# A mixture of experts in blocks of 32 tokens, four to the width of the stationary side, instead of 64 in two

## The chip, the core and the metric

The program runs on one core of one Trainium2 chip, in one launch. The metric is the device time in microseconds. Before the change it is 2938.89 us, the median of three runs (2938.15 to 2939.89).

Engines are named as the profile names them: PE is the matrix engine, PEld its loads of the stationary operand, DVE the vector engine, ACT the scalar engine, POOL the general engine, SP the engine that issues most transfers. A q behind a name (SPq, POOLq) is the engine's sequencer.

## The reference, cut to what matters

The model is two blocks over 256 tokens of width 1024. The change touches only its last stage, a mixture of 32 experts in which each token goes to four:

```python
logits = (ht @ w_router + b_router)
top_val, top_idx = lax.top_k(logits, TOP_K)          # TOP_K = 4 of N_EXPERTS = 32
gates = jax.nn.softmax(top_val, axis=-1)
...
def expert_block(args):
    xblk, e = args
    hg = xblk @ w_gu[e] + b_gu[e]                    # 1024 -> 2 * 1024
    x_glu, x_lin = hg[:, :D_FF], hg[:, D_FF:]
    x_glu = jnp.minimum(x_glu, SWIGLU_LIMIT)
    x_lin = jnp.clip(x_lin, -SWIGLU_LIMIT, SWIGLU_LIMIT)
    act = x_glu * jax.nn.sigmoid(SWIGLU_ALPHA * x_glu) * (x_lin + 1.0)
    return act @ w_down[e] + b_down[e]               # 1024 -> 1024
```

The outputs are added up per token with the gates as weights. All is float32. How many of the 1024 pairs of token and expert fall to each expert depends on the data. The reference's router on its own inputs gives, for experts 0 to 31:

```
10 67 38 48 32  5 12 22 27 21 41 52 50 50 48 39
51 23 70 24 33  8  3 14 12 12 43 70 31 10 24 34
```

## The kernel before, in words

**Blocks.** The routing is computed on the chip. The tokens of an expert are cut into blocks of CAP = 64, and the loop over blocks (`Fori(0, n)` on PE, ACT and DVE, with n read from a register) runs in the order of the experts. By the counts above three experts (1, 18, 27) have more than 64 tokens and so two blocks, the other 29 have one: 35 blocks.

**Weights.** An expert's weights are twelve pieces of 1 MB: pieces 0 to 7 are the gate and up matrix (piece k holds rows 128k to 128k+127 and all 2048 columns), 8 to 11 the down matrix. There are twelve places for them (`wring`), one for each piece, so just one expert is in the chip, and a place is filled again with the next expert's piece when its last reader is through. SP does this in a fixed order, expert by expert and piece by piece: for expert e it reads from a table (`lasts`) which block is the last one of expert e-1, and before piece r it waits until PE has counted that block's piece r as read (`w_free`, lines 434 to 438). An expert's blocks all read the same twelve pieces; the blocks before the last one release nothing to SP.

**POOL as the go-between.** POOL waits for each piece's landing and counts it on to PE (`w_here`, line 2053). Between two blocks it reads the next block's expert from a cell that DVE writes, and only then goes on (lines 2046 to 2050).

**One block on PE**, in the order of its queue (lines 967 to 1007):

- the bias of gate and up (line 974), then for each of 8 pieces four matmuls (line 980): the block's 64 tokens are the stationary side, 512 columns of weights stream past it. Two column groups of the array are used, 64 columns each: group 0 writes partitions 0 to 63 of a PSUM bank, group 1 partitions 64 to 127. Bank 0 gets the gate half, bank 1 the up half;
- the scatter of the block before (line 961): its outputs are added, weighted by the gates, to all 256 tokens in PSUM;
- the gather of the next block's tokens by a one-hot matmul (line 892);
- transposes of the activation (line 993), of the gates' one-hot (line 997) and of the gathered rows (line 899);
- the down projection (line 1006): per piece four matmuls.

A float32 matmul of the program is two records in the trace, so 4 matmuls on each of 8 pieces are x64 there.

**DVE and ACT** compute the activation between the up and the down matmuls: DVE clips the gate (line 1995) and the up half (1997), ACT takes the sigmoid (1307), DVE multiplies (1999, 2002), PE transposes, DVE copies the result back (2005). ACT copies the gathered rows, the one-hot and the block's output out of PSUM (1309 to 1315).

The lines above are those of the kernel before, as in its profile.

Of the kernel before, what the change touches and what calls it, by code (L numbers as in the profile page):

```python
# [57 lines left out]
CAP = 64  # L58
# [57 lines left out]
def build(nc, d):  # L116
# [7 lines left out]
    with ExitStack() as ctx:  # L124
# [50 lines left out]
        def V8(name):  # L175
# [98 lines left out]
        nth = region(11936, BLOCKS)  # L274
        rs = region(11984, BLOCKS)
        sel = region(12032, BLOCKS)
        rankB = region(12080, TT, BLOCKS)
        blocks = region(12176, 1).bitcast(I32)
        cell = region(12177, 1).bitcast(I32)
        experts_of = region(12184, 64).bitcast(I32)  # L280
        lasts = region(12248, E2).bitcast(I32)
# [5 lines left out]
        xg = region(15104, 512)  # L287
        Y = region(16384, 512)
        SGT = region(16896, T)
        SG = region(17152, TT, 2, CAP)  # L290
        xgT = region(17408, 4, 2, CAP)
        actT = region(17920, 4, P)
# [51 lines left out]
        gate_up_done, gate_taken, gather_done, x_taken, S_ready, SG_ready, E_ready = [sem(f"moe_{n}") for n in (  # L344
            "gate_up", "gate_taken", "gather_done", "x_taken", "onehot", "gates_onehot", "bias_onehot")]
# [100 lines left out]
        def _(pe):  # L446
# [442 lines left out]
            def gather():  # L889
                for t in range(TT):  # L890
                    for c in range(2):
                        mm = pe.matmul(psum[CAP * c:CAP * (c + 1), 2, :], S[:, t, :], hs[:, t, c * 512:(c + 1) * 512],  # L892
                                       start=(t == 0), stop=(t == TT - 1), skip_group_check=True)
                mm.then_inc(gather_done, 1)

            def turn_rows(i):
                pe.wait_ge(xg_taken, i)
                for b in range(4):
                    mm = pe.transpose(psum[:, 3, b * P:(b + 1) * P], xg[:, b * P:(b + 1) * P], ident)
# [47 lines left out]
            pe.matmul(psum[:, 2, 432:432 + BLOCKS], ident4[0:E2].rearrange("p a b -> p (a b)"), sel[0:E2, :],  # L947
# [9 lines left out]
            def scatter(stop):  # L957
                for t in range(TT):
                    for c in range(2):
                        r = slice(CAP * c, CAP * (c + 1))  # L960
# [6 lines left out]
            with pe.Fori(0, n) as i:  # L967
# [23 lines left out]
                pe.wait_ge(act_ready, i + 1)  # L991
                for c in range(4):
                    mm = pe.transpose(psum[:, 0, c * P:(c + 1) * P], act_sb[:, c * P:(c + 1) * P], ident)
                mm.then_inc(turn_done, 1)
# [3 lines left out]
                mm.then_inc(sgt_done, 1)  # L998
                turn_rows(i + 2)
                for j in range(4):  # L1000
# [3 lines left out]
                    for f in range(2):  # L1004
                        for c in range(2):
                            mm = pe.matmul(psum[CAP * c:CAP * (c + 1), 2, :], actT[:, j, f * CAP:(f + 1) * CAP],  # L1006
                                           wring[8 + j][:, (2 * f + c) * 512:(2 * f + c + 1) * 512],
                                           start=(j + f == 0), stop=(j + f == 4), skip_group_check=True)
# [6 lines left out]
        def _(act):  # L1015
# [280 lines left out]
            act.activation(xg, psum[:, 2, :], ACT.Copy).then_inc(xg_taken, 1)  # L1296
# [5 lines left out]
            act.activation(xgT.rearrange("p a b c -> p (a b c)"), psum[:, 3, :], ACT.Copy).then_inc(x_taken, 1)  # L1302
            act.wait_ge(cell_ready, 1)
            n = act.value_load(blocks[0:1, 0:1], min_val=E2, max_val=BLOCKS - 1)
            with act.Fori(0, n) as i:
                act.wait_ge(gate_taken, i + 1)
                act.activation(sig, g1, ACT.Sigmoid, scale=1.702).then_inc(sig_ready, 1)  # L1307
                act.wait_ge(gather_done, i + 2)
                act.activation(xg, psum[:, 2, :], ACT.Copy).then_inc(xg_taken, 1)
# [3 lines left out]
                act.activation(xgT.rearrange("p a b c -> p (a b c)"), psum[:, 3, :], ACT.Copy).then_inc(x_taken, 1)  # L1313
# [10 lines left out]
        def _(dve):  # L1324
# [574 lines left out]
            for r in (G4, Y, SGT, region(12184, 64), E, tk4):  # L1899
# [72 lines left out]
            dve.tensor_copy(sel4[:, 0:BLOCKS], psum[:, 2, 432:432 + BLOCKS])  # L1972
# [7 lines left out]
            with dve.Fori(0, n) as i:  # L1980
# [7 lines left out]
                for t in range(TT):  # L1988
                    j = dve.tensor_scalar(SG[:, t], iota[:, 0:CAP].unsqueeze(1).to_broadcast([P, 2, CAP]),
# [9 lines left out]
                dve.scalar_tensor_tensor(lin, lin, 1.0, g1, ALU.add, ALU.mult)  # L1999
                dve.drain()  # L2000
                dve.wait_ge(sig_ready, i + 1)
                dve.tensor_tensor(act_sb, lin, sig, ALU.mult).then_inc(act_ready, 1)
# [112 lines left out]
```

## Time and profile before

| what | value |
|---|---|
| time, median of three runs | 2938.89 us |
| span of the profiled execution | 2936.7 us, 1.5 to 3.2 us under the three runs |
| PE, share of the span busy | 89% |
| DMA over the span | 1049.9 MB, mean 358 GB/s |
| experts' pieces loaded | 256 + 128 = 384 = 32 experts x 12, 1024 KB each |
| first gate and up matmul of block 0 | 1935.4 us |
| last matmul of the last block's down projection | 2924.0 us |

How to read it: the stage of the experts is the last third of the program, from 1935 us to the end. The page's shares are averages over stages with other limits; what holds for the stage is read from windows of it. "busy" for PE is the time in which any matmul is under way. The clock of PE is given as the share granted of its full speed: 1.00 is 2.4 GHz, 0.50 is 1.2 GHz, and in between a stretch had some of both. The time of a record (592 ns for 512 columns) is from its start to its end, while the next ones already run, so the pace is read from the starts, or from a group's time and its count.

### The profile page before, as it was taken

To read this page: it belongs to the slowest core of one execution; us is meant where nothing else is said; L and a number is where in the kernel's file an instruction comes from. 1 tells how busy PE (TensorE), PEld (TensorE's weight loads), DVE (VectorE), ACT (ScalarE), POOL (GpSimd) and SP (SyncE) were. 2 spreads that over 40 slices of the span, in tenths; PEclk is the share of its full clock that TensorE was granted. 3 is DMA by queue.
4 is the path that set the end of the run, shared out by engine and by line. 5 is a ranking of instruction groups with operands and counts; after the bars stand their busy time and mean duration, and the time that the engine had idled before them with its cause. 6 is when DMAs were issued, how large, how long until landed. Compare 5 with 4: busy or idle time off the path is not lost.

```text
span 2936.7 us, 28686 instructions
## 1 busy us (share of the span) xinstructions
PE 2611.4 (89%) x9706; PEld 1214.0 (41%) x9706; DVE 1370.9 (47%) x3397; ACT 619.3 (21%) x1242; POOL 490.4 (17%) x526
## 2 busy tenths in 40 slices
PE   8988788887899988778887899899999999999998
PEld 7753333333366653333333366543333232333333
DVE  5747767776525747777776542431111111111111
ACT  3122212232125122222232121211111111111111
POOL 0124333343200124333333200000000000000000
PEclk9999988999999999999999999889999999999999
DMA  5699999999864699999999843448999999899897
GB/s 218 265 421 418 421 421 421 419 418 421 339 242 158 252 408 414 421 422 421 421 422 421 335 146 119 184 175 358 422 422 422 422 422 422 352 422 422 373 404 296
DMA packets 145293, 1049.90 MB, mean 358 GB/s; under 512 B 16272, under 2 KB 16528, under 8 KB 17968
## 3 DMA queue, kind: packets, MB, share of 16 engines
q0 software_dynamic: 74064, 537.56, 44.1%
q1 hardware_dynamic: 70560, 509.12, 42.5%
q10 hardware_dynamic: 576, 2.13, 0.2%
q8 instruction: 41, 0.67, 0.1%
q14 instruction: 52, 0.43, 0.0%
HBM read 1047.69 MB, written 1.05 MB: 357 GB/s over the span
## 4 chain that ended last, share of the span: by engine, by line
PE 53%; DMA 37%; DVE 5%; ACT 2%; issue 1%; DVEq 1%; another core or an unknown queue 1%; SPq 0%; POOLq 0%
DMA uv_more<-in_peer_uv,rows_of 20%; PE psum L570 14%; DMA big<-in_moe 13%; PE psum L980 11%; PE psum L467 7%; PE psum L1006 5%; PE psum L482 5%; DMA big<-in_peer_uv,rows_of 4%; PE psum L892 1%; PE psum L961 1%; DVE uv_more L1613 1%; PE psum L674 1%; PE psum L587 1%; PE psum L974 1%; DVE big L1613 1%
## 5 line engine op out<-in xcount | busy, mean ns | idle before, releaser
L570 PE MATMUL psum<-big,gdiag 128*128 128x512 f32 x1880 | 909.6, 640 | 228.7 <-ACT gdiag L1089 228.5
L1613 DVE CUSTOM_DVE_ANT_0 big<-psum,big 128x1024 f32<-128x1024 f32 x470 | 574.5, 1224 | 278.5 <-DMA big<-in_peer_uv,rows_of 271.9
L570 PEld LDWEIGHTS psum<-big,gdiag 128*128 128x128 f32 x1880 | 374.2, 204 | 755.1 <-issue 438.9
L2031 POOL DMA_INDIRECT big<-in_peer_uv,rows_of x470 | 445.7, 948 | 1143.1 <-PE psum L570 761.4
L980 PE MATMUL psum<-big 128*64 128x512 f32 x2240 | 500.7, 596 | 23.9 <-POOLq L2053 23.2
L1995 DVE TENSOR_SCALAR big<-psum 128x512 f32<-128x512 f32 x35 | 24.2, 692 | 664.2 <-PE psum L980 664.2
L980 PEld LDWEIGHTS psum<-big 128*64 128x64 f32 x2240 | 152.7, 137 | 370.1 <-issue 273.0
L1006 PE MATMUL psum<-ring,big 128*64 128x512 f32 x1120 | 248.0, 594 | 3.7
L467 PE MATMUL psum<-big,ring 128*128 128x256 f32 x1088 | 241.0, 381 | 1.0 <-DVE big L1375 0.9
L467 PEld LDWEIGHTS psum<-big,ring 128*128 128x128 f32 x1088 | 206.1, 191 | 33.9 <-issue 4.8
L1083 ACT ACTIVATE gelu<-dots,rstd 128x4 f32<-128x4 f32 (+1 forms) x134 | 39.8, 297 | 837.5 <-DVE dots L1613 837.5
L1089 ACT ACTIVATE gdiag<-small,gated 128x128 f32<-128x128 f32 x512 | 164.2, 390 | 50.8 <-DVE gated L1628 50.5
L482 PE MATMUL psum<-ring,big 128*128 128x512 f32 x352 | 156.3, 601 | 2.7 <-DVE big L1452 1.4
L1006 PEld LDWEIGHTS psum<-ring,big 128*64 128x64 f32 x1120 | 92.5, 137 | 136.7 <-issue 132.1
L1307 ACT ACTIVATE big<-big 128x512 f32<-128x512 f32 x35 | 22.0, 630 | 488.6 <-DVE big L1995 488.6
L482 PEld LDWEIGHTS psum<-ring,big 128*128 128x128 f32 x352 | 66.8, 192 | 84.5 <-issue 79.6
L570 PE MATMUL psum<-uv_more,gdiag 128*128 128x512 f32 x168 | 78.9, 592 | 0.0
L1628 DVE SCALAR_TENSOR_TENSOR gated<-gelu,gsum,gexp 128x4 f32<-128x4 f32 (+1 forms) x134 | 29.5, 220 | 92.4 <-ACT gelu L1083 90.5
L961 PE MATMUL psum<-big 64*128 64x512 f32 x288 | 71.5, 615 | 0.7 <-ACT big L1315 0.7
L892 PE MATMUL psum<-big 128*64 128x512 f32 x288 | 71.5, 618 | 0.0
L1315 ACT ACTIVATE big<-psum 128x512 f32<-128x512 f32 x35 | 20.9, 597 | 230.9 <-PE psum L1006 230.9
L1613 DVE CUSTOM_DVE_ANT_0 uv_more<-psum,uv_more 128x1024 f32<-128x1024 f32 x42 | 51.4, 1225 | 25.4 <-DMA uv_more<-in_peer_uv,rows_of 24.9
(385 smaller groups left out, 1955.4 us busy)
## 6 DMA issues: line engine op xcount, KB each, us to landing
big<-in_moe SPq DMA_DIRECT2D x256, 1024.0 KB, 20.1
ring<-in_moe SPq DMA_DIRECT2D x128, 1024.0 KB, 18.9
big<-in_ada SPq DMA_DIRECT2D x24, 1024.0 KB, 11.9
ring<-in_peer_wq SPq DMA_DIRECT2D x16, 1024.0 KB, 10.5
ring<-in_mix_in SPq DMA_DIRECT2D x14, 1024.0 KB, 7.3
ring<-in_a_in SPq DMA_DIRECT2D x8, 1024.0 KB, 9.3
ring<-in_ple_gate SPq DMA_DIRECT2D x8, 1024.0 KB, 8.8
ring<-in_kv SPq DMA_DIRECT2D x8, 1024.0 KB, 8.6
```

The lines of the kernel that those rows point to most:

```text
L467: mm = pe.matmul(psum[:, (m + t) % 3, f * T:(f + 1) * T], w[:, k, c:c + P], rhs[:, k, :], start=(k == 0), stop=(k == KC - 1))
L482: mm = pe.matmul(psum[:, (m + t) % 3, :], lhs[:, k, t * P:(t + 1) * P], w[:, k, :], start=(k == 0), stop=(k == KC - 1))
L570: mm = pe.matmul(psum[:, OUT_BANK[t] + c, :], gdiag[:, n % DIAGS, :], uv[(PICKS * l + n) % ROWS][:, D + c * 512:D + (c + 1) * 512], start= ...
L892: mm = pe.matmul(psum[CAP * c:CAP * (c + 1), 2, :], S[:, t, :], hs[:, t, c * 512:(c + 1) * 512], start=(t == 0), stop=(t == TT - 1), skip_ ...
L961: mm = pe.matmul(psum[:, 4 + 2 * t + c, :], SGT[r, t * P:(t + 1) * P], Y[r, :], start=False, stop=stop, skip_group_check=True)
L980: mm = pe.matmul(psum[CAP * c:CAP * (c + 1), b, :], xgT[:, k % 4, k // 4, :], wring[k][:, (2 * b + c) * 512:(2 * b + c + 1) * 512], start= ...
L1006: mm = pe.matmul(psum[CAP * c:CAP * (c + 1), 2, :], actT[:, j, f * CAP:(f + 1) * CAP], wring[8 + j][:, (2 * f + c) * 512:(2 * f + c + 1) * ...
L1083: act.activation(gelu[:, cols], dots[:, cols], ACT.Gelu_apprx_tanh, scale=rstd[:, t:t + 1]).then_inc(gelu_ready, 1)
L1089: act.activation(gdiag[:, n % DIAGS, :], ident, ACT.Copy, scale=gated[:, n:n + 1]).then_inc(gdiag_ready, 1)
L1613: j = dve.tensor_tensor_reduce(out=u, in0=x, in1=u, scale=1.0, scalar=0.0, op0=ALU.mult, op1=ALU.add, accum_out=dots[:, n:n + 1])
L1628: dve.scalar_tensor_tensor(gated[:, cols], gelu[:, cols], total, gexp[:, cols], ALU.mult, ALU.mult).then_inc(gated_act, 1)
L2031: pool.indirect_dma_start(uv[g % ROWS], None, table, bass.IndirectOffsetOnAxis(rows_of[:, n:n + 1], 0)).then_inc(uv_loaded[g % ROWS], 16)
```

## The change

The block becomes 32 tokens (`CAP = 32`), and the stationary side is split into `GROUPS = P // CAP` = 4 column groups of 32. By the counts above an expert now has one block (17 experts), two (12: experts 2, 3, 10 to 16, 20, 26, 31) or three (1, 18, 27): 50 blocks instead of 35. Group g of the gate and up matmul takes columns 512g to 512g+511 of a piece, so gate and up come to lie in one bank, gate in partitions 0 to 63 and up in 64 to 127. The activation works on 64 partitions of 512 columns instead of 128. The gather writes 256 columns per group, and xg, xgT and actT have half their size. The bias moves behind the eight pieces, and with it the count of piece 7 as read; DVE now starts on the gate half only then. The transposes of the gates' one-hot come before the wait for the activation, those of the activation last. SP's and POOL's code is the same.

```diff
-CAP = 64
+CAP = 32
+GROUPS = P // CAP
...
             def gather():
                 for t in range(TT):
-                    for c in range(2):
-                        mm = pe.matmul(psum[CAP * c:CAP * (c + 1), 2, :], S[:, t, :], hs[:, t, c * 512:(c + 1) * 512],
+                    for c in range(GROUPS):
+                        mm = pe.matmul(psum[CAP * c:CAP * (c + 1), 2, 0:T], S[:, t, :], hs[:, t, c * T:(c + 1) * T],
...
-                for b in range(2):
-                    for c in range(2):
-                        r = slice(E2 * (2 * b + c), E2 * (2 * b + c + 1))
-                        pe.matmul(psum[CAP * c:CAP * (c + 1), b, :], E[r, :], bgu[r, :],
-                                  start=True, stop=False, skip_group_check=True)
                 for k in range(KC):
                     pe.wait_ge(w_here, i * HALVES + (k + 1))
-                    for b in range(2):
-                        for c in range(2):
-                            mm = pe.matmul(psum[CAP * c:CAP * (c + 1), b, :], xgT[:, k % 4, k // 4, :],
-                                           wring[k][:, (2 * b + c) * 512:(2 * b + c + 1) * 512],
-                                           start=False, stop=(k == KC - 1), skip_group_check=True)
-                        if b == 0 and k == KC - 1:
-                            mm.then_inc(gate_up_done, 1)
-                    mm.then_inc(w_free, 1)
+                    for g in range(GROUPS):
+                        mm = pe.matmul(psum[CAP * g:CAP * (g + 1), 0, :], xgT[:, k % 2, k // 2, :],
+                                       wring[k][:, g * 512:(g + 1) * 512],
+                                       start=(k == 0), stop=False, skip_group_check=True)
+                    if k < KC - 1:
+                        mm.then_inc(w_free, 1)
+                for g in range(GROUPS):
+                    r = slice(E2 * g, E2 * (g + 1))
+                    mm = pe.matmul(psum[CAP * g:CAP * (g + 1), 0, :], E[r, :], bgu[r, :],
+                                   start=False, stop=True, skip_group_check=True)
+                mm.then_inc(w_free, 1)
...
-                            mm = pe.matmul(psum[CAP * c:CAP * (c + 1), 2, :], actT[:, j, f * CAP:(f + 1) * CAP],
+                            g = 2 * c + f
+                            mm = pe.matmul(psum[CAP * g:CAP * (g + 1), 2, :], actT[:, j, f, :],
...
-                dve.wait_ge(gate_up_done, i + 1)
-                dve.tensor_scalar(g1, psum[:, 0, :], 7.0, None, ALU.min).then_inc(gate_taken, 1)
+                half = slice(0, 2 * CAP)
                 dve.wait_ge(w_free, i * HALVES + KC)
-                dve.tensor_scalar(lin, psum[:, 1, :], 7.0, -7.0, ALU.min, ALU.max)
+                dve.tensor_scalar(g1[half], psum[half, 0, :], 7.0, None, ALU.min).then_inc(gate_taken, 1)
+                dve.tensor_scalar(lin[half], psum[2 * CAP:4 * CAP, 0, :], 7.0, -7.0, ALU.min, ALU.max)
```

How the instructions stand on PE from the last piece of gate and up to the first of down, before (in these rows a matmul is one of the program's, and the size is what it writes, partitions x columns; psum is PSUM, big and ring are the SBUF arrays that hold weights, tokens and one-hots, small holds the identity):

```order
L980 MATMUL psum<-big 64x512 x4
L961 MATMUL psum<-big 128x512 x4
L892 MATMUL psum<-big 64x512 x4
L993 MATMUL psum<-small,big 128x128 x4
L997 MATMUL psum<-small,big 128x128 x2
L897 REGISTER_ALU
L899 MATMUL psum<-small,big 128x128 x4
L1001 REGISTER_ALU
L1006 MATMUL psum<-ring,big 64x512 x4
```

and the same place now (line numbers of the changed kernel):

```order
L976 MATMUL psum<-big 32x512 x4
L983 MATMUL psum<-big 32x512 x4
L963 MATMUL psum<-big 128x512 x4
L894 MATMUL psum<-big 32x256 x8
L993 MATMUL psum<-small,big 128x128 x2
L899 REGISTER_ALU
L901 MATMUL psum<-small,big 128x128 x2
L998 MATMUL psum<-small,big 128x64 x4
L1002 REGISTER_ALU
L1008 MATMUL psum<-ring,big 32x512 x4
```

The bias (L983) stands behind the pieces, the gather is eight matmuls of 256 columns, and the four transposes of the activation (L998, half the width) now stand directly ahead of the down projection, which needs their copy.

On DVE, from the end of gate and up to the end of the block, before (names in brackets are semaphores; moe_expert_taken is what POOL counts when it has read the next expert):

```order
L1995 TENSOR_SCALAR big<-psum 128x512 [waits moe_gate_up]
L1996 ISA
L1997 TENSOR_SCALAR big<-psum 128x512 [waits moe_w_free]
L1999 SCALAR_TENSOR_TENSOR big<-big 128x512
L2002 TENSOR_TENSOR big<-big 128x512 [waits moe_sigmoid]
L2003 ISA
L2003 COPY big<-big 128x64
L2005 COPY big<-psum 128x512 [waits moe_act_turned]
L2007 ISA [waits moe_expert_taken]
```

and now:

```order
L1997 ISA
L1998 TENSOR_SCALAR big<-psum 64x512 [waits moe_w_free]
L1999 TENSOR_SCALAR big<-psum 64x512
L2001 SCALAR_TENSOR_TENSOR big<-big 64x512
L2004 TENSOR_TENSOR big<-big 64x512 [waits moe_sigmoid]
L2005 ISA
L2005 COPY big<-big 128x32
L2007 COPY big<-psum 128x256 [waits moe_act_turned]
L2009 ISA [waits moe_expert_taken]
```

Both clips wait for the same count now, piece 7 and the bias; the four steps keep their 512 columns on half the partitions, and only the copy back is half as long.

## Rows read from the trace of the kernel before

**Rows 1.** The page: shares of the last chain; one costly group, count behind the x.

```profile
PE 53%; DMA 37%; DVE 5%; ACT 2%; issue 1%; DVEq 1%; another core or an unknown queue 1%; SPq 0%; POOLq 0%
...
L1995 DVE TENSOR_SCALAR big<-psum 128x512 f32<-128x512 f32 x35 | 24.2, 692 | 664.2 <-PE psum L980 664.2
```

**Rows 2.** Windows: stretch, its length, engines' busy us, PE's clock, DMA share, GB/s.

```profile
1935.40:1991.00 55.60, 55.39 (x270) 19.64 (x268) 9.11 (x22) 8.18 (x12) 0.00 (x0) 1.00 0.55 227
2207.00:2494.00 287.00, 268.15 (x1244) 87.13 (x1239) 42.12 (x101) 38.70 (x56) 0.00 (x0) 1.00 1.01 422
2504.00:2514.00 10.00, 10.00 (x52) 3.39 (x50) 1.08 (x5) 1.88 (x2) 0.00 (x0) 1.00 0.14 39
```

**Rows 3.** Timeline of SP's issues of pieces: start us, us, what, count.

```profile
1937.37 12.34 SPq L438 DMA_DIRECT2D big<-in_moe  x8
...
1991.84 12.34 SPq L438 DMA_DIRECT2D big<-in_moe  x8
...
2477.97 1.82 SPq L438 DMA_DIRECT2D ring<-in_moe  x1
...
2511.41 12.35 SPq L438 DMA_DIRECT2D big<-in_moe  x8
...
2790.71 12.34 SPq L438 DMA_DIRECT2D big<-in_moe  x8
```

**Rows 4.** Issue to landing, us, of the pieces issued at 1991.84, 1939.08 and 2477.97.

```profile
big<-in_moe SPq DMA_DIRECT2D x1, 1024.0 KB, 4.8
...
big<-in_moe SPq DMA_DIRECT2D x1, 1024.0 KB, 7.1
...
ring<-in_moe SPq DMA_DIRECT2D x1, 1024.0 KB, 26.1
```

**Rows 5.** Timeline of PE over one block at its own pace.

```profile
1988.84 1.09 PE L974 MATMUL psum<-big 32*64 32x512 f32 x8
1989.86 13.95 PE L980 MATMUL psum<-big 128*64 128x512 f32 x64
2003.74 1.99 PE L961 MATMUL psum<-big 64*128 64x512 f32 x8
2005.66 1.94 PE L892 MATMUL psum<-big 128*64 128x512 f32 x8
...
2009.07 7.09 PE L1006 MATMUL psum<-ring,big 128*64 128x512 f32 x32
2016.08 1.09 PE L974 MATMUL psum<-big 32*64 32x512 f32 x8
```

**Rows 6.** Timeline of PE where it waits for pieces, in brackets idle time before.

```profile
2489.23 1.94 PE L980 MATMUL psum<-big 128*64 128x512 f32 x8 [0.54 <-POOLq L2053]
2491.73 1.94 PE L980 MATMUL psum<-big 128*64 128x512 f32 x8 [0.56 <-POOLq L2053]
```

**Rows 7.** Timeline of PE and PEld in a stage with four column groups of 32.

```profile
828.31 3.64 PE L519 MATMUL psum<-big,cond 128*32 128x512 f32 x32
...
828.76 0.13 PEld L519 LDWEIGHTS psum<-big,cond 128*32 128x32 f32 x4 [0.30 <-issue]
```

**Rows 8.** Timeline of DVE in block 0 and at the end of expert 18's first block.

```profile
1948.53 0.69 DVE L1995 TENSOR_SCALAR big<-psum 128x512 f32<-128x512 f32 x1 [13.64 <-PE psum L980]
...
1950.92 0.69 DVE L2002 TENSOR_TENSOR big<-big 128x512 f32<-128x512 f32 x1
...
2505.42 0.14 DVE L2007 COPY big<-big 1x1 int32 x1 [4.17 <-POOLq L2050]
```

**Rows 9.** Windows ahead of the stage, and PE's gather there.

```profile
1902.00:1911.00 9.00, 3.29 (x17) 2.35 (x16) 6.87 (x13) 5.17 (x13) 0.00 (x0) 0.83 0.60 234
1911.00:1935.00 24.00, 21.16 (x103) 14.10 (x101) 14.56 (x64) 3.48 (x8) 0.00 (x0) 0.57 0.00 0
...
1924.84 3.68 PE L892 MATMUL psum<-big 128*64 128x512 f32 x8
```

**Rows 10.** Timeline of PE: the last block's down projection.

```profile
2916.88 7.09 PE L1006 MATMUL psum<-ring,big 128*64 128x512 f32 x32
```

More of the change, by code:

```diff
@@ L273, in build @@
         nb = region(11888, BLOCKS)
[L274 to L281, printed above, removed]
+        nth = region(11952, BLOCKS)
+        rs = region(12016, BLOCKS)
+        sel = region(12080, BLOCKS)
+        blocks = region(12144, 1).bitcast(I32)
+        cell = region(12145, 1).bitcast(I32)
+        lasts = region(12152, E2).bitcast(I32)
+        rankB = region(15616, TT, BLOCKS)
+        experts_zero = region(15744, BLOCKS + 16)
+        experts_of = experts_zero.bitcast(I32)
         S = region(14144, TT, CAP)
@@ L286, in build @@
         sel4 = region(14976, BLOCKS + 16)
-        xg = region(15104, 512)
+        xg = region(15104, D // GROUPS)
         Y = region(16384, 512)
         SGT = region(16896, T)
-        SG = region(17152, TT, 2, CAP)
-        xgT = region(17408, 4, 2, CAP)
-        actT = region(17920, 4, P)
+        SG = region(17152, TT, GROUPS, CAP)
+        xgT = region(17408, 2, GROUPS, CAP)
+        actT = region(17920, 4, 2, CAP)
         g1 = region(18432, 512)
@@ L343, in build @@
             "nblocks", "starts", "selection", "table")]
-        gate_up_done, gate_taken, gather_done, x_taken, S_ready, SG_ready, E_ready = [sem(f"moe_{n}") for n in (
-            "gate_up", "gate_taken", "gather_done", "x_taken", "onehot", "gates_onehot", "bias_onehot")]
+        gate_taken, gather_done, x_taken, S_ready, SG_ready, E_ready = [sem(f"moe_{n}") for n in (
+            "gate_taken", "gather_done", "x_taken", "onehot", "gates_onehot", "bias_onehot")]
         turn_done, actT_taken, sgt_done, sgt_taken, out_taken, moe_done = [sem(f"moe_{n}") for n in (
@@ L897, in turn_rows @@
                 pe.wait_ge(xg_taken, i)
-                for b in range(4):
+                for b in range(2):
                     mm = pe.transpose(psum[:, 3, b * P:(b + 1) * P], xg[:, b * P:(b + 1) * P], ident)
@@ L990, in _ @@
                 gather()
[L991 to L994, printed above, removed]
                 pe.wait_ge(SG_ready, i + 1)
@@ L998, in _ @@
                 mm.then_inc(sgt_done, 1)
+                pe.wait_ge(act_ready, i + 1)
                 turn_rows(i + 2)
+                for j in range(4):
+                    mm = pe.transpose(psum[:, 0, 2 * CAP * j:2 * CAP * (j + 1)], act_sb[0:2 * CAP, j * P:(j + 1) * P],
+                                      ident[0:2 * CAP, 0:2 * CAP])
+                mm.then_inc(turn_done, 1)
                 for j in range(4):
@@ L1005, in _ @@
                         for c in range(2):
-                            mm = pe.matmul(psum[CAP * c:CAP * (c + 1), 2, :], actT[:, j, f * CAP:(f + 1) * CAP],
+                            g = 2 * c + f
+                            mm = pe.matmul(psum[CAP * g:CAP * (g + 1), 2, :], actT[:, j, f, :],
                                            wring[8 + j][:, (2 * f + c) * 512:(2 * f + c + 1) * 512],
-                                           start=(j + f == 0), stop=(j + f == 4), skip_group_check=True)
+                                           start=(j == 0), stop=(j == 3), skip_group_check=True)
                     mm.then_inc(w_free, 1)
@@ L1295, in _ @@
             act.wait_ge(gather_done, 1)
-            act.activation(xg, psum[:, 2, :], ACT.Copy).then_inc(xg_taken, 1)
+            act.activation(xg, psum[:, 2, 0:T], ACT.Copy).then_inc(xg_taken, 1)
             act.wait_ge(gT_done, 1)
@@ L1306, in _ @@
                 act.wait_ge(gate_taken, i + 1)
[L1307 removed]
+                act.activation(sig[0:2 * CAP], g1[0:2 * CAP], ACT.Sigmoid, scale=1.702).then_inc(sig_ready, 1)
                 act.wait_ge(gather_done, i + 2)
[L1309 removed]
+                act.activation(xg, psum[:, 2, 0:T], ACT.Copy).then_inc(xg_taken, 1)
                 act.wait_ge(sgt_done, i + 1)
@@ L1898, in _ @@
                 dve.tensor_tensor(hs[:, t, :], hs[:, t, :], row_s, ALU.add)
-            for r in (G4, Y, SGT, region(12184, 64), E, tk4):
+            for r in (G4, Y, SGT, experts_zero, E, tk4):
                 dve.memset(r, 3.0e38 if r is tk4 else 0.0)
```

18 lines of the change are left out of this document (9 added, 9 removed).

## The prediction

> **What bounds the kernel now.** I read the page's chain of waits first: over the program PE ends 53% of it and DMA 37% [rows 1], which does not say how the experts' stage stands. So I read windows of that stage, then SP's issues, then PE block by block. Between 2207 and 2494 us the transfers run at a DMA share of 1.01 and 422 GB/s, at PE's full clock [rows 2]. An expert's twelve pieces are 12 x 1.0486 MB, which at 422 GB/s is 29.82 us, 2.485 us a piece. Where PE waits, its groups of eight start 2.50 us apart, with 0.56 us idle [rows 6]: there DMA is the bound. Where PE has its pieces, a block goes from bias to bias in 2016.08 - 1988.84 = 27.24 us [rows 5]. So the two are close: 29.82 us of transfer per expert against 27.24 us of PE per block.
>
> The third thing to see is SP standing still. It issues expert 1's first piece at 1937.37 and expert 2's only at 1991.84, expert 18's last at 2477.97 and expert 19's first at 2511.41 [rows 3]. Those are the experts with two blocks: the first block frees no place, so nothing can be fetched until the second begins to read. The transfers then dry up, to a share of 0.14 between 2504 and 2514 us and 0.55 between 1935 and 1991 [rows 2]. This happens with three experts now. The group of line 1995 ran 35 times [rows 1], which is the number of blocks that the token counts give for 64.
>
> **What the change does to this.** It removes nothing from the transfers: 31 experts x 29.82 = 924.4 us still have to pass after block 0 has begun. It makes a block cheaper on PE, where most blocks were no longer the bound, and it raises the experts with more than one block from 3 to 15, three of them with three. So I make the sum along the transfers.
>
> *A block on PE.* In the one stage that already has four column groups of 32, 32 records of 512 columns took 3.64 us, and PEld brings four stationary sides every 0.43 us [rows 7]: 0.107 us a record, against 13.88 / 64 = 0.217 now [rows 5]. Pieces: 64 x 0.107 = 6.9 us instead of 13.9. Bias: eight records as now, 1.0 us [rows 5]. Then the way through DVE: the last record ends about 0.5 us after its successor could have started (592 ns against the pace), and the four steps took 1950.92 + 0.69 - 1948.53 = 3.1 us [rows 8], their columns unchanged; 3.6 us. Scatter 1.9 and gather (16 records of 256 columns in four groups, half of the 1.9 of now) 0.95 us [rows 5] lie beside that chain and no longer quite cover it, since the gate half no longer gets its head start. Behind it come the transposes, about 0.6 us, and DVE's copy back, which nothing on PE covers any more: at half the columns between 0.35 us and the 0.69 us of a full step [rows 8], with the hand-overs about 0.7. That is 4.9 us from bias to down. Down: 32 x 0.107 = 3.4 us. Together 6.9 + 1.0 + 4.9 + 3.4 = 16.2 us. Bounds: 15 if the chain hid fully, 20 if the small-column records don't overlap.
>
> The Trainium skill ("TensorE: Matmul & The Clock Gate", section "Measured speedup vs the span model") has 2.38 times for three column groups of 32. Scaled to four that is an estimate of 3.2 times, 0.135 us a record and a block of some 18.9 us, which would add about 10 us to the total. I go by the row, which is this kernel's own and shows four.
>
> *Experts with one block:* 16.2 us of PE against 29.82 us of transfer. Every place is free long before its piece is due. Gain on PE 11 us a block, worth nothing: what is late is the piece.
>
> *Experts with two blocks or three* (experts 1 to 30: eleven and three; expert 31 is in the tail). Their first block runs at the pace of the landings. Say its last piece lands at t. POOL must finish its count, read the next expert and count on; at expert 18 the piece landed at 2477.97 + 26.1 = 2504.07 [rows 3, 4] and DVE's copy, which waits for POOL's reading, came at 2505.42 [rows 8]: 1.4 us. PE's last down piece, 0.9 us, lies under that. The next block's first piece then takes PE 0.43 + 0.59 = 1.0 us, SP issues, and a piece sent into empty queues lands 4.8 us later [rows 4]. The next landing is at t + 7.3 instead of t + 2.5: a stall of 4.8 us. Bounds 4.0 (POOL hidden) to 5.5. 14 x 4.8 = 67 us. After a restart the second piece can be late too: that of 1939.08 took 7.1 us [rows 4], where 4.8 + 2.49 - 1.72 (SP's spacing, 12.34 us for eight [rows 3]) = 5.6 would do. Between 0 and 1.5 us; I take 0.7 for each of 15 restarts: 10 us.
>
> With three blocks a whole block passes between the first and the last in which nothing can be fetched: 3 x 16.2 = 49 us.
>
> *PE's clock.* The first blocks will leave PE idle some 1.5 us of every 2.5 while it follows the landings; now it is 0.56 [rows 6], and the clock stays full [rows 2]. Ahead of the stage PE was idle most of 1902 to 1911 us, and from 1911 to 1935 its clock stood at 0.57 on the mean; the same gather took 3.68 us there [rows 9] against 1.94 [rows 5], that is at 1.2 GHz. How PE's clock answers to short, regular idle times no row shows. I assume that it falls to 1.2 GHz in the paced part and comes back in the dense part between piece 7 and the down projection. Then piece 7, the bias and part of the scatter take twice their time, some 2 us, of which about 0.8 lies in the wait for piece 11. So 1.2 us for each of 15 experts: 18 us. Bounds: nothing, if the clock holds; 8 us each, if it stays low to the end of the block.
>
> *Start and end.* SP's first issue moves from 1937.37 [rows 3] by -0.9 (the first piece is read faster) and by about +0.5 for four more compare steps of DVE in the routing (0 to 1): 1937.0. Expert 31's second block starts 1.45 us after its last piece and begins its down projection 12.8 us later; from there to the end of the span it is 2936.7 - 2916.88 = 19.8 us now [rows 10], less 7.1 - 3.4 = 3.7. That is a tail of 30.4 us after the last landing.
>
> **The sum.** 1937.0 + 2.3 (first piece, 4.8 - 2.5) + 924.4 = 2863.7; + 67 + 10 + 49 + 18 = 3007.7; + 30.4 = 3038 us of span, 101 more than now. The runs lie 2.2 us above the span of the profiled execution (2938.9 against 2936.7), so 3040 us.
>
> **Rivals.**
>
> 1. *The clock holds.* Same stalls, without the 18 us: 3022. For it: the clock has held at 0.56 us of idle in 2.5 [rows 2, 6]. Against it: the idle time is nearly three times as long. 25%.
>
> 2. *The clock stays low in the dense parts too.* Each burst starts cold and the blocks that follow do not win it back: 15 x 8 = 120 instead of 18, and the dense blocks (three in the middle, one at the end) some 14 us longer each: 3040 + 102 + 56, near 3200. Against it: at 1935.4 us the clock was back at 1.00 when dense matmuls began [rows 2]. 8%. [...]
>
> 3. *The four column groups don't run side by side* in this loop, so that a block stays near 27 us: 50 x 27.2 from 1935 on, and 12 us of end: about 3310. Against it rows 7 speak plainly. 4%.
>
> 4. *Faster: the stalls vanish.* If SP could refill places during an expert's earlier blocks, or POOL's and PE's turn were hidden, only the halved PE time would remain: 2863.7 + 30.4 + 2.2 = 2896. The place that decides is the issue behind a several-block expert, and it is better than now only while all stalls together stay under 2936.7 - 2863.7 - 30.4 = 43 us. The three blocks in the middle cost 49 us by themselves. SP's pause from 1937 to 1991 [rows 3] is the plain evidence against it. 3%, and 1% for landing within 0.2%.
>
> **How the numbers follow.** The forecast has the remaining 59%, 3025 to 3060 by its own bounds (block 15 to 18 us, stall 4.0 to 5.5, second piece 0 to 1.5). 8 in 10: from 3000, where the clock holds and the stalls are at their low bounds (56 + 0 + 45 + 0 instead of 67 + 10 + 49 + 18, and a tail of 29: 2996), to 3085, where the clock costs 4 us at each expert. About 0.2% (6 us) is what a measurement can tell from no change. Faster 0.03, the same 0.01, slower 0.96.
>
> **What will show it.** Right: the block groups run x50; the pieces' matmuls take about 6.9 us per dense block; SP pauses after 14 experts, some 7 us from last landing to next landing with two blocks and 23 with three; DMA share 1.0 in runs of one-block experts; PE far less busy in the stage. The clock terms are seen in the windows of one-block experts (0.5 to 0.8 granted, or 1.00). It is wrong if SP's pauses are missing, if a block's pace on PE is not 15 to 18 us, or if one-block experts follow each other at other than 29.8 us.

## The result: slower by 2.9%, through stalls between experts

The changed kernel takes 3025.36 us, the median of four runs (3021.69 to 3028.63), against 2938.52 us before (2934.24 to 2939.89): a ratio of 1.0286, interval 1.0272 to 1.0300 (the two medians alone give 1.0296). A second set of five runs gave 3024.76 us and 1.0287. The forecast was 3040 us, from 3000 to 3085. The profiled execution has a span of 3019.9 us; its own time was 3021.69 us.

The page of the changed kernel: span, busy times, PE's clock in 40 slices of the span, and the two rows that answer to [rows 1]:

```profile
span 3019.9 us, 34301 instructions
PE 2537.2 (84%) x11962; PEld 1140.1 (38%) x11962; DVE 1425.4 (47%) x3566; ACT 656.6 (22%) x1332; POOL 488.0 (16%) x526
PEclk9999989999999999999999998799879999988998
...
DMA 46%; PE 43%; DVE 5%; ACT 2%; issue 2%; DVEq 1%; SPq 1%; POOLq 0%; POOL 0%
...
L1998 DVE TENSOR_SCALAR big<-psum 64x512 f32<-64x512 f32 x50 | 34.1, 683 | 639.6 <-PE psum L983 639.6
```

The last row counts the blocks: 50 instead of 35. DMA ends 46% of the chain instead of 37%, and PE 43% instead of 53%: the stage moved from PE to the transfers.

The timeline of PE: a dense block (it answers to [rows 5]), then three pieces of expert 31's first block, which follows the landings [rows 6], then the last down projection [rows 10]:

```profile
1973.21 7.07 PE L976 MATMUL psum<-big 128*32 128x512 f32 x64 [0.40 <-POOLq L2055]
1980.22 1.06 PE L983 MATMUL psum<-big 32*32 32x512 f32 x8
1981.21 1.99 PE L963 MATMUL psum<-big 64*128 64x512 f32 x8
1983.13 1.07 PE L894 MATMUL psum<-big 128*32 128x256 f32 x16
...
1986.13 3.64 PE L1008 MATMUL psum<-ring,big 128*32 128x512 f32 x32 [0.61 <-DVE big L2007]
1989.57 1.07 PE L976 MATMUL psum<-big 128*32 128x512 f32 x8
...
2971.79 1.85 PE L976 MATMUL psum<-big 128*32 128x512 f32 x8 [0.55 <-POOLq L2055]
2974.27 1.07 PE L976 MATMUL psum<-big 128*32 128x512 f32 x8 [0.64 <-POOLq L2055]
2976.76 1.92 PE L976 MATMUL psum<-big 128*32 128x512 f32 x8 [1.42 <-POOLq L2055]
...
3003.48 3.64 PE L1008 MATMUL psum<-ring,big 128*32 128x512 f32 x32 [0.61 <-DVE big L2007]
```

From first piece to first piece a dense block takes 1989.57 - 1973.21 = 16.36 us, against 27.24 before. Where PE follows the landings its groups start 2.49 us apart, as before, and take 1.07 or 1.9 us: it sits idle for up to 1.42 us ahead of each. That idle time is the part of the gain that is worth nothing.

SP's issues (answers to [rows 3]), then the transfer's share in four stretches [rows 2]: one-block experts twice, with seven two-block experts in a row between them, then expert 1 with three blocks:

```profile
1937.84 8.09 SPq L440 DMA_DIRECT2D big<-in_moe  x8
...
1990.69 7.33 SPq L440 DMA_DIRECT2D big<-in_moe  x8
...
2025.31 7.33 SPq L440 DMA_DIRECT2D big<-in_moe  x8
...
2309.55 7.33 SPq L440 DMA_DIRECT2D big<-in_moe  x8
...
2344.33 7.33 SPq L440 DMA_DIRECT2D big<-in_moe  x8
```

```profile
2100.00:2245.00 145.00, 106.91 (x664) 22.38 (x664) 21.16 (x54) 16.26 (x29) 0.00 (x0) 0.79 1.01 422
2245.00:2500.00 255.00, 228.91 (x1916) 72.54 (x1920) 60.52 (x156) 51.40 (x86) 0.00 (x0) 0.98 0.88 363
2670.00:2810.00 140.00, 100.98 (x627) 21.49 (x627) 20.17 (x49) 15.53 (x27) 0.00 (x0) 0.79 1.01 422
...
1943.00:1991.00 48.00, 43.57 (x376) 14.37 (x372) 12.82 (x33) 10.11 (x18) 0.00 (x0) 1.00 0.57 236
```

Behind one-block experts the transfers never stop: share 1.01, 422 GB/s. Behind two-block experts SP starts again every 34.62 us (2025.31 - 1990.69; 34.78 from 2309.55 to 2344.33; eight such distances, up to 35.04) instead of every 29.82, and the share falls to 0.88; with three blocks, to 0.57.

A stall is read as the distance between two landings. Expert 2's last piece was issued at 2006.18 and took 16.5 us; expert 3's first was issued at 2025.31 and took 4.7 (the issues of these two stretches):

```profile
ring<-in_moe SPq DMA_DIRECT2D x1, 1024.0 KB, 16.5
...
big<-in_moe SPq DMA_DIRECT2D x1, 1024.0 KB, 4.7
```

With all decimals that is 7.33 us between landings, 4.84 more than the usual 2.485. Summed in this way over the whole stage (landings of the profiled execution, all 31 loads):

| term of the sum | predicted, us | measured, us |
|---|---|---|
| landing of expert 1's first piece | 1941.8 | 1943.2 |
| 371 further pieces at 2.485 | 921.9 | 921.9 |
| 11 stalls behind two blocks | 11 x 4.8 = 53 | 55.4 (7.31 to 8.27 from landing to landing, mean 7.52, less 2.485 each) |
| 3 stalls behind three blocks | 3 x (4.8 + 16.2) = 63 | 64.4 (23.74, 24.42 and 23.68 from landing to landing, less 2.485 each) |
| late pieces within an expert (forecast: second pieces) | 10 | 4.3, of which second pieces 1.8 |
| PE's clock | 18 | about 2, within the 55.4 and the 64.4 above |
| tail after the last landing | 30.4 | 30.8 |
| span | 3038 | 3019.9 |

### The profile page after: what moved, and what is told of

Same layout as the page of the kernel before. It is cut to its first block, busy times and chain, and to the rows that moved or that the text cites. A ratio compares the mean times of both kernels' runs of the same rounds, so it can differ in the third digit from the quotient of the medians.

```text
span 3019.9 us, 34301 instructions
## 1 busy us (share of the span) xinstructions
PE 2537.2 (84%) x11962; PEld 1140.1 (38%) x11962; DVE 1425.4 (47%) x3566; ACT 656.6 (22%) x1332; POOL 488.0 (16%) x526
## 4 chain that ended last, share of the span: by engine, by line
DMA 46%; PE 43%; DVE 5%; ACT 2%; issue 2%; DVEq 1%; SPq 1%; POOLq 0%; POOL 0%
DMA uv_more<-in_peer_uv,rows_of 19%; DMA big<-in_moe 15%; PE psum L572 13%; DMA ring<-in_moe 7%; PE psum L469 6%; PE psum L976 6%; DMA big<-in_peer_uv,rows_of 5%; PE psum L484 5%; PE psum L1008 2%; PE psum L963 1%; DVE uv_more L1615 1%; PE psum L983 1%; PE psum L589 1%; PE psum L676 1%; DVE big L1615 1%
## 5 line engine op out<-in xcount | busy, mean ns | idle before, releaser
L976 PE MATMUL psum<-big 128*32 128x512 f32 x3200 | 441.0, 677 | 143.6 <-POOLq L2055 143.5
L1998 DVE TENSOR_SCALAR big<-psum 64x512 f32<-64x512 f32 x50 | 34.1, 683 | 639.6 <-PE psum L983 639.6
L976 PEld LDWEIGHTS psum<-big 128*32 128x32 f32 x3200 | 99.3, 115 | 471.8 <-POOLq L2055 351.7
L1008 PE MATMUL psum<-ring,big 128*32 128x512 f32 x1600 | 185.7, 595 | 35.3 <-DVE big L2007 29.8
L1309 ACT ACTIVATE big<-big 64x512 f32<-64x512 f32 x50 | 31.5, 629 | 578.6 <-DVE big L1998 578.6
L963 PE MATMUL psum<-big 64*128 64x512 f32 x408 | 102.5, 621 | 0.7 <-ACT big L1317 0.7
L1008 PEld LDWEIGHTS psum<-ring,big 128*32 128x32 f32 x1600 | 53.1, 109 | 129.4 <-issue 100.9
L1317 ACT ACTIVATE big<-psum 128x512 f32<-128x512 f32 x50 | 29.9, 597 | 222.6 <-PE psum L1008 222.6
L2009 DVE COPY big<-big 1x1 int32 x50 | 6.9, 138 | 121.1 <-POOLq L2052 121.1
```

Of the source, the lines that this page charges most:

```text
L963: mm = pe.matmul(psum[:, 4 + 2 * t + c, :], SGT[r, t * P:(t + 1) * P], Y[r, :], start=False, stop=stop, skip_group_check=True)
L976: mm = pe.matmul(psum[CAP * g:CAP * (g + 1), 0, :], xgT[:, k % 2, k // 2, :], wring[k][:, g * 512:(g + 1) * 512], start=(k == 0), stop=Fal ...
L1008: mm = pe.matmul(psum[CAP * g:CAP * (g + 1), 2, :], actT[:, j, f, :], wring[8 + j][:, (2 * f + c) * 512:(2 * f + c + 1) * 512], start=(j = ...
L1309: act.activation(sig[0:2 * CAP], g1[0:2 * CAP], ACT.Sigmoid, scale=1.702).then_inc(sig_ready, 1)
L1998: dve.tensor_scalar(g1[half], psum[half, 0, :], 7.0, None, ALU.min).then_inc(gate_taken, 1)
```

## The experiments

All of them are edits of the changed kernel but the second. The profile shows that stalls are there; the experiments ask whether they are all of the loss, what they consist of, and why the clock cost nearly nothing.

### One block for every expert, in both tilings

```diff
-            dve.tensor_scalar(nb[0:E2, :], counts, CAP + 0.5, 1.0, ALU.is_gt, ALU.add)
+            dve.tensor_scalar(nb[0:E2, :], counts, 2000.5, 1.0, ALU.is_gt, ALU.add)
...
-                dve.scalar_tensor_tensor(nb[0:E2, :], counts, CAP * k + 0.5, nb[0:E2, :], ALU.is_gt, ALU.add)
+                dve.scalar_tensor_tensor(nb[0:E2, :], counts, 2000.5 + k, nb[0:E2, :], ALU.is_gt, ALU.add)
```

Changed kernel: 

> The changed kernel with every expert cut to one block: 32 blocks, tokens of rank 32 and up are left out. Theory (the loss is the transfers standing still behind experts with several blocks): no stall and no second block at the end. First landing 1943.2 + 1.2, 31 x 29.82 less 2.5, then 14 us from the last landing to the end: a span of about 2881 us, time 2885, some 140 us under the changed kernel and 54 under the kernel before. Rival (more and smaller blocks cost PE time and clock everywhere): the 18 blocks that go are worth their 16.4 us of PE only where PE is the bound; if the clock of the paced stretches were the loss, it would stay, and the time would be above 2900.

Kernel before, same edit: 

> The kernel before with every expert cut to one block of 64: 32 blocks, tokens of rank 64 and up are left out. Theory: transfers are the bound throughout, PE's 27.24 us a block stay under 29.82, and the last block ends about 4 us after its last landing instead of 1: time 2886, within 4 us of the changed kernel cut in the same way. So halving a block's PE time is worth next to nothing when no expert has two blocks. Rival (PE's time per block bounds the stage before): 32 x 27 = 872 us is below the transfers, but with PE as the bound the cut changed kernel would be faster by 10 us or more.

Measured: 2889.0 us with blocks of 32 (ratio 0.9847, 0.9831 to 0.9864) and 2885.33 us with blocks of 64 (0.9834, 0.9817 to 0.9850). The window from 2000 to 2860 us, of the first and then of the second:

```profile
2000.00:2860.00 860.00, 615.76 (x3882) 128.98 (x3884) 122.86 (x314) 102.61 (x170) 0.00 (x0) 0.81 1.01 422
```

```profile
2000.00:2860.00 860.00, 812.61 (x3788) 269.91 (x3786) 136.94 (x323) 119.23 (x175) 0.00 (x0) 1.00 1.01 422
```

PE is busy 616 us in one and 813 in the other, and 422 GB/s pass in both: with one block to an expert the quicker block buys nothing. Neither does PE's clock, at 0.81 here for 860 us, cost anything that shows: the medians differ by 3.7 us one way, the spans of the profiled executions (2880.8 and 2883.0) by 2.2 us the other.

### The new tiling with the old number of blocks

```diff
-            dve.tensor_scalar(nb[0:E2, :], counts, CAP + 0.5, 1.0, ALU.is_gt, ALU.add)
+            dve.tensor_scalar(nb[0:E2, :], counts, 64.5, 1.0, ALU.is_gt, ALU.add)
...
-                dve.scalar_tensor_tensor(nb[0:E2, :], counts, CAP * k + 0.5, nb[0:E2, :], ALU.is_gt, ALU.add)
+                dve.scalar_tensor_tensor(nb[0:E2, :], counts, 64 * k + 0.5, nb[0:E2, :], ALU.is_gt, ALU.add)
```

> The changed kernel with its 32-token blocks, but as many blocks per expert as the kernel before has (35: two for experts 1, 18 and 27, else one); tokens beyond are left out. Theory: three stalls of 5.0 us come back on top of the one-block kernel, and nothing else: 2885 + 15 = about 2900. Then the four column groups by themselves are worth 36 us against the kernel before at the same number of blocks, and the 15 blocks more are what turns that into a loss. Rival (the column groups or their extra hand-overs cost by themselves): not under 2938.

Measured: 2902.13 us (0.9901, 0.9877 to 0.9925), under the kernel before by 29 us by the ratio and by 34 by the medians (it had 2936.21 beside it); the profiled executions differ by 40 (2936.7 and 2897.0). The three stalls that are left measure 7.43, 7.29 and 8.19 us from landing to landing. In the kernel before the same three are 25.64, 12.11 and 12.28 us (the middle one from the landing at 2504.07 to 2511.41 + 4.8, [rows 3, 4]); and the tail is 14.3 us instead of 23.2. That is 27 and 9 of the 40 us, and the tiling by itself is a gain. Of the 27, 18 lie at expert 1. There the kernel before is held up by PE: the first block of expert 1 goes through its pieces without a wait (timeline of PE, kernel before),

```profile
1962.62 13.95 PE L980 MATMUL psum<-big 128*64 128x512 f32 x64
```

and the second reads its first piece only at 1989.86 [rows 5]. With the shorter blocks the first one waits for its last pieces there, as elsewhere. For the other two stalls and the tail the way on PE from the end of the pieces to the next block is the reason that fits, though no run varies it: 2016.08 - 2003.74 = 12.3 us before [rows 5], 1989.57 - 1980.22 = 9.4 now, and a piece takes half as long, so that a first block ends sooner after its last landing. The 15 further blocks take 123 us between the medians (3025.36 - 2902.13) and turn the gain into a loss of 87.

### Eight more experts with a second block

```diff
-            dve.tensor_scalar(nb[0:E2, :], counts, CAP + 0.5, 1.0, ALU.is_gt, ALU.add)
+            dve.tensor_scalar(nb[0:E2, :], counts, 16.5, 1.0, ALU.is_gt, ALU.add)
```

> The changed kernel that gives a second block to every expert with more than 16 tokens: 58 blocks, the eight more are empty (experts 4, 7, 8, 9, 17, 19, 28, 30; whole computation kept). Theory: eight stalls more of 5.0 to 5.2 us: 41 us, 3066. Rival (a block's own PE time counts): 8 x 16.4 = 131 us, 3156.

Measured: 3065.05 us (1.0427, 1.0410 to 1.0444), 40 us over the changed kernel: 5.0 us for each of the eight blocks, though they hold no token. It is the number of several-block experts that is paid for, not the tokens in them.

### POOL's turn between two blocks, longer and earlier

Longer, by two more reads of the cell:

```diff
                 e = pool.value_load(cell[0:1, 0:1], min_val=0, max_val=E2 - 1)
+                e = pool.value_load(cell[0:1, 0:1], min_val=0, max_val=E2 - 1)
+                e = pool.value_load(cell[0:1, 0:1], min_val=0, max_val=E2 - 1)
```

> The changed kernel with POOL reading the next block's expert three times instead of once between two blocks (whole computation kept). Theory: POOL's turn of 1.4 us is on the path of each of the 14 stalls and of the last expert's second block, since PE's last down piece takes only 0.9 us beside it; two readings more are about 1.1 us, 15 x 1.1 = 16 us: 3041. One-block experts hide it in the 2.49 us to the next landing. Rival (PE's remaining work hides POOL's turn): 3025, no change.

Earlier, with the next expert read before the block's last piece is waited for:

```diff
-                e = pool.value_load(cell[0:1, 0:1], min_val=0, max_val=E2 - 1)
+                was = pool.value_load(cell[0:1, 0:1], min_val=0, max_val=E2 - 1)
+                e = pool.value_load(cell[0:1, 1:2], min_val=0, max_val=E2 - 1)
...
+                pool.wait_ge(w_loaded[HALVES - 1], was * 16 + 16)
+                pool.sem_inc(w_here, 1)
```

> The changed kernel with POOL reading the next block's expert before it waits for the last piece of a block, not after (DVE leaves it the block's own and the next expert, POOL reads both; whole computation kept). Theory: POOL's turn leaves the path, and the next block's first piece starts when PE is through with the last down piece, about 1.0 us after the landing instead of 1.46: stalls of 4.5 instead of 5.0 us, 15 x 0.46 = 7 us less than the changed kernel, 3018. Landing to landing behind a two-block expert 6.9 us instead of 7.4. Rival (something else ends last there): no change.

Measured: 3039.26 us (1.0349) and 3019.91 us (1.0265, 1.0249 to 1.0282; the changed kernel had 3024.76 beside it). SP's restarts in the row of two-block experts, of the longer and then of the earlier turn:

```profile
2426.54 7.33 SPq L440 DMA_DIRECT2D big<-in_moe  x8
2462.29 7.33 SPq L440 DMA_DIRECT2D big<-in_moe  x8
```

```profile
2345.69 7.33 SPq L440 DMA_DIRECT2D big<-in_moe  x8
...
2414.55 7.33 SPq L440 DMA_DIRECT2D big<-in_moe  x8
2448.68 7.33 SPq L440 DMA_DIRECT2D big<-in_moe  x8
```

They come 35.75 us apart with the longer turn and 34.13 with the earlier one (over all eight distances 35.75 to 36.42 and 34.13 to 34.65), between 34.62 and 35.04 without either. From landing to landing the two-block stalls are 8.4 to 8.6 us with the longer turn; with the earlier one they are 6.8 to 7.0, and 7.1 to 7.3 behind experts 10, 20 and 26. In the time the earlier turn shows less plainly: the medians differ by 4.9 us where 7 were expected, and its interval overlaps that of the changed kernel (1.0272 to 1.0301). POOL's reading lies on the path of every restart; but hiding it gives back only half a microsecond of five. What then remains is PE's last piece of the down projection (1.06 us for 8 records), the first piece of the next block and the transfer's way in.

### Work that keeps PE busy

Four matmuls that nothing uses stand behind each of pieces 0 to 6, so that PE hardly idles while it follows the landings:

```diff
                     if k < KC - 1:
                         mm.then_inc(w_free, 1)
+                        for g in range(GROUPS):
+                            pe.matmul(psum[CAP * g:CAP * (g + 1), 3, T:2 * T], xgT[:, k % 2, k // 2, :], late[:, 0:T],
+                                      start=True, stop=True, skip_group_check=True)
```

> The changed kernel with four matmuls of 256 columns more after each gate and up piece, whose results nothing reads (0.43 us of PE a piece, behind the release of the piece; whole computation kept). Theory: one-block experts hide it (20 us of PE against 29.8 us of transfers), the three blocks in the middle of three and the last block pay 8 x 0.43 = 3.4 us each, 14 us; the clock in the paced stretches (0.79 granted in the changed kernel) rises, which gives back at most the 1.4 us that two stalls are longer at: 3037. Rival (the low clock of the paced stretches costs time): under 3025. Rival (PE's time per block bounds): 50 x 3.4 = 170 us more.

Measured: 3073.98 us (1.0460, 1.0442 to 1.0478), 49 us over the changed kernel where 14 were expected. The clock did what was wanted; the same stretches as above:

```profile
2100.00:2245.00 145.00, 101.72 (x960) 30.55 (x954) 21.42 (x55) 18.07 (x30) 0.00 (x0) 1.00 1.01 422
2245.00:2500.00 255.00, 236.54 (x2424) 95.86 (x2428) 52.77 (x138) 45.26 (x74) 0.00 (x0) 1.00 0.83 337
```

The loss is in the second one, the row of two-block experts. SP's issues in it, and PE's pace in an earlier stretch of the same kind:

```profile
2358.25 10.35 SPq L440 DMA_DIRECT2D big<-in_moe  x8
...
2397.01 10.35 SPq L440 DMA_DIRECT2D big<-in_moe  x8
```

```profile
2046.01 0.64 PE L982 MATMUL psum<-big 128*32 128x256 f32 x8
2046.44 1.07 PE L976 MATMUL psum<-big 128*32 128x512 f32 x8
2047.30 0.64 PE L982 MATMUL psum<-big 128*32 128x256 f32 x8
2047.73 1.07 PE L976 MATMUL psum<-big 128*32 128x512 f32 x8
```

A piece now takes PE 1.29 us (2047.73 - 2046.44) instead of 0.86, and no wait stands between them. Both blocks of such an expert are dense: half of its pieces have landed when its first block begins, and the others land ahead of their turn. Twice (16.36 + 7 x 0.43) = 38.74 us, and SP's restarts are 38.76 us apart. I had counted the extra work in the last block alone. That gave a new statement to test: PE's two dense blocks, 32.7 us, lie 1.9 us under the 34.65 us that the transfers set, and only what goes beyond that costs time.

### The same with a quarter and with half of the columns

```diff
-                            pe.matmul(psum[CAP * g:CAP * (g + 1), 3, T:2 * T], xgT[:, k % 2, k // 2, :], late[:, 0:T],
+                            pe.matmul(psum[CAP * g:CAP * (g + 1), 3, T:T + 64], xgT[:, k % 2, k // 2, :], late[:, 0:64],
```

64 columns: 

> The changed kernel with the extra matmuls of the run before (four behind each of pieces 0 to 6 of a block, no use to the result), but 64 columns each instead of 256. With 256 the time rose by 49 us where 14 were expected. Theory: I had counted the extra work in the last block of an expert only, where it is dense. But where several-block experts follow each other the first block finds its pieces landed and is dense too: SP's restarts lie 34.65 us apart in the changed kernel, set by transfers (29.82 us and a stall of 4.9), and two dense blocks of PE take 2 x 16.36 = 32.7, so PE has 1.9 us left; with 7 x 0.43 = 3.0 us more in each block PE becomes the bound (2 x 19.38 = 38.75, which is the distance of the restarts measured there). With 64 columns the extra is 7 x 0.107 = 0.75 us a block, 1.5 for two: under the 1.9 that are left, so the restarts of two-block experts stay 34.65 apart, and only the middle blocks of three experts and the tail pay 0.75 each: some 3028 us. Rival (the extra work lies on the path at every block, whatever its size): a quarter of 49, 12 us over the changed kernel, 3037, restarts 35.7 apart. Clock in the paced stretches: between 0.8 and 1.00.

128 columns: 

> The same with 128 columns in each extra matmul: 7 x 0.215 = 1.5 us a block. Theory: two dense blocks take 2 x 17.86 = 35.7 us, 1.1 over the 34.65 that the transfers set; eight two-block experts that follow another of several blocks pay 1.1 each, three of three blocks 1.5 to 2.6, the tail 1.5: 16 to 18 us over the changed kernel, 3041 us, restarts 35.7 apart. Rival (on the path at every block): half of 49, 3050 us, restarts 36.7 apart.

Measured: 3025.78 us (1.0289, 1.0275 to 1.0303) and 3035.69 us (1.0326, 1.0311 to 1.0340), so 0 to 1 and some 10 us over the changed kernel. SP's restarts with 64, then with 128 columns:

```profile
2415.31 8.11 SPq L440 DMA_DIRECT2D big<-in_moe  x8
2449.97 8.11 SPq L440 DMA_DIRECT2D big<-in_moe  x8
```

```profile
2313.25 8.86 SPq L440 DMA_DIRECT2D big<-in_moe  x8
2349.02 8.86 SPq L440 DMA_DIRECT2D big<-in_moe  x8
2384.79 8.86 SPq L440 DMA_DIRECT2D big<-in_moe  x8
```

With 64 columns they lie 34.66 us apart (others up to 35.26), with 128 35.77 in seven of eight distances, which is twice (16.36 + 7 x 0.215) = 35.73. The extra work is free up to the edge and paid in full beyond it: the statement holds, and the rival that has it on the path at every block (3037 and 3050) falls. For 128 columns my sum was 5 us too high for the medians; in the profiled execution the stage, from expert 1's first landing to the end, is 14 us longer than the changed kernel's (1091.0 against 1076.8), and 2 of them are won back ahead of the stage.

### The changed kernel once more

> The changed kernel as it is, beside the three others on the same chip: 3025, block groups and stalls as in its first profile (7.4 us from landing to landing behind two-block experts, 24 behind three-block ones).

Measured: 3024.76 us (3019.99 to 3025.49). It carries the comparison with the earlier turn of POOL, and its landings show how a stall varies from one execution to the next: behind expert 10 it is 7.31 us in the first profile and 8.07 in this one. In this one the bias behind that expert's piece 7 ran at half speed,

```profile
2261.79 1.93 PE L983 MATMUL psum<-big 32*32 32x512 f32 x8
```

where it took 1.06 us in the first. Not all of the spread is the clock: behind expert 12 the stall is 7.47 and 7.72 us, with 1.06 us for the bias in both.

## Why the prediction was right, and which of its terms were not

**What bounds the stage.** Right. The transfers set the pace, and 50 blocks of a quicker kind lose to 35 of a slower one because each further several-block expert stops SP once. One block to an expert gives the same time in either tiling; eight more two-block experts cost 40 us.

**The block on PE.** 16.2 us forecast, 16.36 measured. The row of this kernel's own four-group stage [rows 7] decided it: 32 records in 3.64 us there and in the down projection here. The Trainium skill's figure for three groups ("TensorE: Matmul & The Clock Gate", section "Measured speedup vs the span model"), scaled up, gave an estimate of 18.9 us; the trace does not agree with that scaling.

**The stalls.** 4.8 us forecast, 5.03 measured on the mean, and its parts are shown by the runs: 0.5 us come back when POOL reads earlier, 1.0 is added when it reads twice more. The three middle blocks cost 64.4 - 3 x 5.03 = 49.3 us, against 49.

**The second piece.** 10 us forecast, 1.8 measured. 0.86 us lie between SP's issues after most restarts, where I had 1.72, and the second piece comes 2.48 us after the first in most of them and 0.3 to 0.9 later in three (experts 1, 4 and 27). Another 2.5 us are single late pieces in the middle of experts, which I had no term for; they are not explained. Piece 8 of expert 17, 0.64 us late, is late in the kernel before too, by 0.70.

**PE's clock: the step that was mis-sized.** I assumed that each of 15 first blocks runs in the pace of the landings and comes out of it with a cold piece 7, a cold bias and part of a cold scatter, 1.2 us each, 18 in all. The clock did fall, to 0.79 of full speed over the one-block stretches. But three things were otherwise.

First, most several-block experts follow another one, and the gate and up of their first block is dense but for a short wait near its end (expert 3's first block, timeline of PE):

```profile
2040.55 6.22 PE L976 MATMUL psum<-big 128*32 128x512 f32 x56
2047.55 1.07 PE L976 MATMUL psum<-big 128*32 128x512 f32 x8 [0.79 <-POOLq L2055]
```

Over 2245 to 2500 us the clock stood at 0.98. Besides expert 1, where the window shows 1.00, only experts 10, 18, 20, 26 and 31 follow a one-block expert.

Second, in the paced part the clock goes up and down within one expert, as the pieces at 1.85, 1.07 and 1.92 us show, so that it depends on chance at which level piece 7 falls. The bias right behind piece 7, with the block after it, shows it for experts 10, 20 and 26, and the bias alone for expert 18 (timeline of PE):

```profile
2263.94 1.06 PE L983 MATMUL psum<-big 32*32 32x512 f32 x8
...
2273.77 1.92 PE L976 MATMUL psum<-big 128*32 128x512 f32 x16 [0.28 <-POOLq L2055]
...
2538.16 1.91 PE L983 MATMUL psum<-big 32*32 32x512 f32 x8
...
2619.82 1.93 PE L983 MATMUL psum<-big 32*32 32x512 f32 x8
...
2626.67 3.64 PE L1008 MATMUL psum<-ring,big 128*32 128x512 f32 x32 [0.61 <-DVE big L2007]
2630.10 1.93 PE L976 MATMUL psum<-big 128*32 128x512 f32 x16
...
2804.93 1.64 PE L983 MATMUL psum<-big 32*32 32x512 f32 x8
...
2814.87 1.50 PE L976 MATMUL psum<-big 128*32 128x512 f32 x12
```

Where the bias took 1.06 us, that is full speed, PE waits 0.28 us for POOL, and the stall is 7.31 us. Where it took 1.64 and 1.93 us there is no such wait: PE is late itself, and the stalls are 7.87 and 8.27. With the extra matmuls and the clock at 1.00 the same three are 7.34, 7.42 and 7.39. Expert 18 has three blocks; its bias took 1.91 us, and its stall of 24.42 is 0.7 longer than the two others of its kind. In the second profile the bias took 1.06 us there and the stall is 23.65, while expert 10's was cold. So the cold clock costs 0 to 0.9 us at such a place.

Third, by the scatter the clock is back at full speed (1.99 to 2.05 us at these four places), sooner than I had it. Experts 18, 20 and 26 with some 2 us together stand against the 18 us of my sum; at experts 10 and 31 the bias took 1.06 us and nothing was lost.

The forecast's span of 3038 us lies 18 above the measured one: 16 by this term and 6 by the late pieces, less some 4 by which the start, the stalls and the tail came out longer. The range from 3000 had left room for a clock that costs nothing.

Rival 1 (the clock holds, 3022) came out nearest in time, but for another reason than the one that it named: the clock falls, and it is almost never on the path. Rival 2 has each burst start cold. The Trainium skill ("TensorE: Matmul & The Clock Gate", section "HAM oscillation — how this bites in real kernels") describes a kernel in which every burst does so, with waits for the next weights that are longer than the 1.4 us here. The trace agrees in part only: in the paced stretch pieces of 1.07 us stand among those of 1.9, and the dense blocks were at full speed.

**The tail.** 30.4 us forecast, 30.8 measured.

## What to carry to other kernels

Where weights stream through a ring that holds one expert, a block before the last one of an expert frees nothing, so each expert that gets a second block pays the way from its last landing to the next restart. It is then the number of such experts that is to be kept low, and a quicker block is worth what the transfers leave of it.

A clock loss is priced by the place where it falls, not by how much of the time the clock is low: here it stood at 0.8 for hundreds of microseconds at no cost.

Count how much room the second resource has before adding work that looks hidden: 1.9 us in 34.65 were free, and the next microsecond was paid in full.

No version beat both kernels with all tokens in. Keeping the gain of the new tiling (some 30 us at 35 blocks) would need experts of 33 to 64 tokens to read each piece for two blocks before it is released, so that they stay at one stop; that was not tried.

## What the runs showed of the hardware that was not expected

- PE's clock swings within an expert at regular idle times: pieces of 1.07 us and of 1.9 us follow each other with 0.55 to 1.42 us of idle between them, and the mean over long stretches is 0.79 to 0.81. With extra matmuls of 64 columns behind each piece it was 0.88 over 2100 to 2245 us, and with 256 columns 1.00.
- Four column groups of 32 run side by side in this loop too, as [rows 7] had suggested: 32 records of 512 columns in 3.64 us against 7.09 in two groups of 64 [rows 10], a factor of 1.95.
- One more read of a cell by POOL costs about 0.5 us on the path (1.0 us for two).
